# Selecting the top 256 keys of three query tiles by a bitwise threshold search in place of rounds of eight maxima

## The diff under test

For tiles 7, 6 and 5 the 32 rounds are replaced by a search for the 256th largest value, one bit of the float at a time: 32 passes per tile, 96 in all. A pass is a ScalarE activation over the whole tile, Sign(score x sign + trial), with the row's sum accumulated; from the sum VectorE decides in two small instructions whether the bit stays and writes the next trial value (the pass for the sign bit has four). The passes stand in ScalarE's program among the copies of the projections (24 in the k and v part, 72 in the q part); the small instructions stand in VectorE's program between the 64 rounds of tiles 2 and 3, which still run there. Three chains, one per tile, take turns. In the attention steps seven pieces per tile turn the found value into the mask; among keys equal to the threshold a prefix sum (scan) picks the first ones. The 32 rounds of tile 4 are now all within the attention steps. The norm gains of the routing get a buffer of their own, since the scores now stay in use, and the square of the residual rows goes to another buffer for that.

```diff
-        f_gains = score[:, 0:D]
+        f_gains = junk[:, :]
...
-        rounds = [(i, r) for i in range(2, T) for r in range(RPT)]
-        EARLY = 100
-        LAST = H * (T - 1) - 4
+        BITS = (7, 6, 5)
+        NBIT = 32
+        PIECES = 7
+        rounds = [(i, r) for i in range(2, T) for r in range(PIECES if i in BITS else RPT)]
+        EARLY = 2 * RPT
+        passes = [(j, k) for k in range(NBIT) for j in range(len(BITS))]
+        KV_PASSES, Q_PASSES = (4, 4, 4, 4, 4, 4), (11, 11, 10, 10, 10, 10, 10, 0)
...
             plan = [[] for _ in range(NS)]
-            spent, given, s = 0, 0, 0
-            for (i, r), c in zip(rounds[EARLY:], cost):
...
+            for i in range(2, T):
+                todo = [(at, r) for at, r in rounds[EARLY:] if at == i]
+                first = 0 if i == 4 else H * (i - 1) - 4
+                steps = range(first, H * i - 4)
+                room = sum(max(step_of_pe(s) - step_of_dve(s), 10) for s in steps)
+                n, given = 0, 0
+                for s in steps:
+                    given += max(step_of_pe(s) - step_of_dve(s), 10)
+                    while n < len(todo) and (n + 0.5) * room < given * len(todo):
+                        plan[s].append(todo[n])
+                        n += 1
...
+                    sp.wait_ge(k_low, T)
                     sp.dma_start(f_gains, g.dram["ffn_norm_g"][1].partition_broadcast(P)).then_inc(route_loaded, 16)
...
+            todo = iter(passes)
+
+            def count_passes(n):
+
+                for _ in range(n):
+                    j, k = next(todo)
+                    i = BITS[j]
+                    if k == 0:
+                        act.wait_ge(edged, j + 1)
+                        act.activation(bi(i), sc(i), ACT.Sign, accum_out=b_sum[:, j:j + 1]).then_inc(counted[j], 1)
+                    else:
+                        act.wait_ge(tried[j], k)
+                        act.activation(bi(i), sc(i), ACT.Sign, scale=b_sign[:, j:j + 1], bias=b_try[:, j:j + 1],
+                                       accum_out=b_sum[:, j:j + 1]).then_inc(counted[j], 1)
+
             for i in range(KV_EARLY - 1, T):
                 if i >= KV_EARLY:
                     copy_kv(i)
                 copy_k(i - 1)
+                count_passes(KV_PASSES[i - KV_EARLY + 1])
...
                 if i in (2, 3):
                     q_to_high(i - 2)
+                count_passes(Q_PASSES[i])
             copy_q(T - 1)
...
-                        act.wait_ge(squared, i)
-                    else:
-                        act.wait_ge(k_low, T)
-                    act.activation(junk[:, :], h[:, i, :], ACT.Square, accum_out=ssum[:, i:i + 1]).then_inc(squared, 1)
+                        act.wait_ge(f_stored, 16 * i)
+                        act.wait_ge(p_turned, t_no[("hn", i - 1)] + 1)
+                    act.activation(f_hr, h[:, i, :], ACT.Square, accum_out=ssum[:, i:i + 1]).then_inc(squared, 1)
...
+            def update(j, k):
+
+                n, at = P * (BITS[j] + 1), slice(j, j + 1)
+                dve.wait_ge(counted[j], k + 1)
...
+                b = NBIT - 1 - k
+                chain(dve.tensor_scalar(b_hit[:, at].bitcast(I32), b_sum[:, at], b_count[:, at], float(2 ** b), ALU.is_gt, ALU.mult))
+                dve.scalar_tensor_tensor(b_try[:, at].bitcast(I32), b_hit[:, at].bitcast(I32), 2 ** b | (2 ** b >> 1), b_try[:, at].bitcast(I32),
+                                         ALU.bitwise_xor, ALU.bitwise_xor).then_inc(tried[j], 1)
+
+            def finish_bits(i, r):
+
+                s, j, n = sc(i), BITS.index(i), P * (i + 1)
...
+                if r == 0:
+                    dve.wait_ge(tried[j], NBIT)
+                    chain(dve.tensor_scalar(thr, b_try[:, at], -1.0, None, ALU.mult))
+                    chain(dve.scalar_tensor_tensor(bi(i), s, sign, thr.to_broadcast([P, n]), ALU.mult, ALU.is_gt, accum_out=over))
+                elif r == 1:
...
+                    chain(dve.tensor_scalar(bi(i), s, thr, None, ALU.is_gt, ALU.add, accum_out=over))
+                elif r == 2:
+                    chain(dve.tensor_scalar(need, over, -1.0, float(TOPK), ALU.mult, ALU.add))
+                    chain(dve.scalar_tensor_tensor(bi(i), s, thr, bi(i), ALU.is_ge, ALU.add))
+                elif r == 3:
+                    chain(dve.tensor_scalar(s, bi(i), 1.0, None, ALU.is_equal))
+                elif r == 4:
+                    chain(dve.tensor_tensor_scan(s, s, s, 0.0, ALU.add, ALU.max))
+                elif r == 5:
+                    chain(dve.scalar_tensor_tensor(bi(i), s, need, bi(i), ALU.is_gt, ALU.is_ge))
+                else:
+                    chain(dve.tensor_scalar(bi(i), bi(i), -NEG, None, ALU.mult))
+
+            def search(i, r, between=None):
+
+                if i in BITS:
+                    finish_bits(i, r)
+                    return
                 s = sc(i)
                 if r == 0:
                     chain(edge(s, i, INADMISSIBLE))
                 chain(dve.max(max8[:, :], s))
+                if between is not None:
+                    update(*between)
                 chain(dve.match_replace(s, max8[:, :], s, TAKEN))
...
-            for i, r in rounds[:EARLY]:
-                search(i, r)
+            for k in range(NBIT):
+                search(*rounds[2 * k], between=(0, k))
+                search(*rounds[2 * k + 1], between=(1, k))
+                update(2, k)
```

More of the change, by code:

```diff
@@ L737, in attention_block @@
         score = sb("score", [P, offs[T] - offs[2]])
+        junk = sb("junk", [P, D])
         f_hr = ring[:, KT * S:KT * S + D]
         f_hnT = ring[:, KT * S + D:KT * S + 2 * D].rearrange("p (k c) -> p k c", k=KT)
-        f_gains = score[:, 0:D]
+        f_gains = junk[:, :]
         f_wr = w_ki[:, :, :].rearrange("p k n -> p (k n)")[:, 0:KT * NR].rearrange("p (k n) -> p k n", k=KT)
@@ L750, in attention_block @@
         hr = KTd[:, 0:2, :]
-        junk = sb("junk", [P, D])
         ktmp = [junk[:, n * HALF:(n + 1) * HALF].rearrange("p (c q) -> p c q", q=P) for n in range(2)]
@@ L757, in attention_block @@
         kidup = score[:, 2 * T * HD:4 * T * HD]
+        small = st[:, :, :].rearrange("p a b -> p (a b)")
+        b_sign, b_count, b_past, b_sum, b_try, b_hit, b_over, b_at, b_need = (small[:, 3 * q:3 * q + 3] for q in range(9))
         def sc(i):
@@ L771, in attention_block @@
         ki_var = sem("ki_var"); ki_dev = sem("ki_dev"); ki_ready = sem("ki_ready"); ki_turned = sem("ki_turned")
+        counted = [sem(f"counted{j}") for j in range(3)]; tried = [sem(f"tried{j}") for j in range(3)]; edged = sem("edged")
         ki_high = sem("ki_high"); ki_low = sem("ki_low"); dots_done = sem("dots_done"); relu_done = sem("relu_done"); dots_used = sem("dots_used")
@@ L828, in attention_block @@
         RPT = TOPK // 8
-        rounds = [(i, r) for i in range(2, T) for r in range(RPT)]
-        EARLY = 100
-        LAST = H * (T - 1) - 4
+        BITS = (7, 6, 5)
[5 more added lines that the diff above has]
+        KV_PASSES, Q_PASSES = (4, 4, 4, 4, 4, 4), (11, 11, 10, 10, 10, 10, 10, 0)
+        assert sum(KV_PASSES) + sum(Q_PASSES) == len(passes)
         def step_of_pe(s):
@@ L840, in step_of_dve @@
             return 15 * (s // H + 1) + 20 + {0: 145, WO_LAG: 122, MEAN_LAG: 25, NORM_LAG: 150, ROUTE_LAG: 20}.get(s % H if s >= H else None, 0)
-        def cost_of_round(i):
-            return 31 * (i + 1) + 20
         def spread():
-            room = [max(step_of_pe(s) - step_of_dve(s), 10) for s in range(LAST)]
-            cost = [cost_of_round(i) for i, _ in rounds[EARLY:]]
             plan = [[] for _ in range(NS)]
-            spent, given, s = 0, 0, 0
-            for (i, r), c in zip(rounds[EARLY:], cost):
[L852 to L857, removed]
+            for i in range(2, T):
[9 more added lines that the diff above has]
+                        n += 1
+                assert n == len(todo)
             return plan
@@ L1411, in _ @@
                 chain(edge(bi(i), i, -NEG))
-            def search(i, r):
+            for j, i in enumerate(BITS):
+                edge(sc(i), i, INADMISSIBLE).then_inc(edged, 1)
+            chain(dve.memset(b_try, -2.0))
+            def update(j, k):
+                n, at = P * (BITS[j] + 1), slice(j, j + 1)
+                dve.wait_ge(counted[j], k + 1)
+                if k == 0:
+                    chain(dve.tensor_scalar(b_sign[:, at], b_sum[:, at], float(2 * TOPK - 1 - n), 2.0, ALU.is_gt, ALU.mult))
+                    chain(dve.tensor_scalar(b_sign[:, at], b_sign[:, at], -1.0, None, ALU.add))
+                    chain(dve.tensor_scalar(b_count[:, at], b_sign[:, at], float(2 * TOPK - 1 - n), None, ALU.mult))
+                    dve.tensor_scalar(b_past[:, at], b_count[:, at], float(n - 1), 0.5, ALU.add, ALU.mult).then_inc(tried[j], 1)
+                    return
[3 more added lines that the diff above has]
+                                         ALU.bitwise_xor, ALU.bitwise_xor).then_inc(tried[j], 1)
```

(11 more changed lines are left out.)

## What the kernel has to compute

```python
dots = jnp.einsum('bthd,bsd->bths', qi_t, ki).astype(jnp.float32)
score = jnp.einsum('bths,bth->bts', jax.nn.relu(dots), wi_t)
admissible = key_chunk[None, :] <= q_chunk[:, None]      # chunks of 64 keys
score = jnp.where(admissible[None], score, -jnp.inf)
_, idx = lax.top_k(score, top_k)                          # top_k = 256, lower index first among equals
...
logits = jnp.einsum('btngd,btknd->btngk', q_t, k_sel) * (HEAD_DIM ** -0.5)
p = jax.nn.softmax(logits, axis=-1)
o = jnp.einsum('btngk,btknd->btngd', p, v_sel)
```

## Where the time went without the edit

| what | value |
| --- | --- |
| measured time, median of 3 (range) | 2568.9 us (2567.68 to 2573.04) |
| profiled execution: its own time, its span | 2570.48 us, 2568.7 us |
| mean granted TensorE clock over the span | 0.935 of full speed |
| TensorE busy | 2292.6 us, 89% |
| VectorE busy | 2050.6 us, 80% |
| ScalarE busy | 1511.0 us, 59% |
| GpSimd busy | 385.1 us, 15% |
| MAX8 of the search, 192 in all | 171.5 us on VectorE, mean 893 ns |
| MATCH_REPLACE8 of the search, 192 in all | 168.1 us on VectorE, mean 875 ns |
| first layer, before the attention layer | about 0 to 1093 us of the span |
| projections of k, v and q once the scores are done | about 1238 to 1395 us |
| attention steps | about 1395 to 1870 us |

### Its profile

One profiled execution on the slowest core, in us unless ns is written; L12 is line 12 of the kernel. 1 busy time (PEld: TensorE's weight loads), 2 busy tenths in 40 slices (PEclk: granted clock), 3 DMA queues, 4 the chain that ended last, 5 costly groups with the idle time before them and its releaser, 6 DMA issues. The chain is left out here.

```text
span 2568.7 us, 30300 instructions
## 1 busy us (share of the span) xinstructions
PE 2292.6 (89%) x10330; PEld 1701.8 (66%) x10330; DVE 2050.6 (80%) x2538; ACT 1511.0 (59%) x1945; POOL 385.1 (15%) x328
## 2 busy tenths in 40 slices
PE   7999597699999999489999888999948999999991
PEld 4444286588888888355445667788827888888881
DVE  5999853799999998546998688887247999998885
ACT  2454551588888887315322444555517888888872
POOL 0888500100000000200222000000000000000002
PEclk9999798799999999789998799999968999999996
DMA  9200001999999999550002000000039999999995
GB/s 312 84 0 1 11 37 39 372 396 399 401 399 402 399 402 400 212 203 1 1 9 101 25 25 25 26 26 25 9 117 377 401 399 401 399 402 399 402 362 213
DMA packets 230372, 553.07 MB, mean 215 GB/s; under 512 B 15417, under 2 KB 31873, under 8 KB 230048
## 3 DMA queue, kind: packets, MB, share of 16 engines
q1 hardware_dynamic: 213632, 500.30, 51.9%
q0 software_dynamic: 13824, 50.34, 5.1%
q10 hardware_dynamic: 2832, 1.34, 0.2%
HBM read 497.42 MB, written 58.20 MB: 216 GB/s over the span
## 5 line engine op out<-in xcount | busy, mean ns | idle before, releaser
L1980 DVE TENSOR_TENSOR m_ring_low<-ring,m_hw 128x1024 fp32r<-128x1024 f32 x768 | 911.3, 1223 | 79.9 <-ACT m_hw L1714 73.8
L1714 ACT ACTIVATE m_hw<-ring 128x1024 fp32r<-128x1024 f32 x768 | 796.3, 1059 | 197.5 <-PE ps L93 142.3
L91 PE MATMUL ps<-m_hw,m_xhl 128*128 128x512 f32 x1024 | 411.7, 402 | 8.4 <-DVE m_xhl L1996 8.4
L93 PE MATMUL ps<-m_hw,m_xhl 128*128 128x512 f32 x1024 | 406.7, 397 | 0.0
L92 PE MATMUL ps<-m_ring_low,m_xhl 128*128 128x512 f32 x1024 | 405.3, 396 | 0.0
L1673 POOL DMA_INDIRECT m_xg<-hr_dram,m_toku x64 | 68.0, 1063 | 1189.0 <-PE ps L1817 992.2
L91 PEld LDWEIGHTS ps<-m_hw,m_xhl 128*128 128x128 f32 x1024 | 194.3, 190 | 52.3 <-DVE m_xhl L1996 9.6
L463 PE MATMUL ps<-c_hnT,ring 128*128 128x512 f32 x512 | 224.4, 599 | 5.1 <-DMA ring<-in_conv_w_in_dram 3.8
L93 PEld LDWEIGHTS ps<-m_hw,m_xhl 128*128 128x128 f32 x1024 | 193.9, 189 | 45.4
L92 PEld LDWEIGHTS ps<-m_ring_low,m_xhl 128*128 128x128 f32 x1024 | 194.4, 190 | 43.5
L1083 ACT ACTIVATE ring<-ps 128x1024 f32<-128x1024 f32 (+7 forms) x144 | 99.2, 689 | 199.2 <-PE ps L1251 198.7
(11 more groups left out here) (269 smaller groups left out, 3382.1 us busy)
## 6 DMA issues: line engine op xcount, KB each, us to landing
ring<-in_moe_w_gate_dram SPq DMA_DIRECT2D x64, 2048.0 KB, 16.8
ring<-in_moe_w_up_dram SPq DMA_DIRECT2D x64, 2048.0 KB, 17.2
ring<-in_moe_w_down_dram SPq DMA_DIRECT2D x64, 2048.0 KB, 16.1
y_dram<-m_y SPq DMA_DIRECT2D x64, 512.0 KB, 14.6
ring<-in_conv_w_in_dram SPq DMA_DIRECT2D x16, 512.0 KB, 7.4
hr_dram<-ring SPq DMA_DIRECT2D x16, 512.0 KB, 2.6
ring<-in_attn_w_in_dram SPq DMA_DIRECT2D x4, 2048.0 KB, 25.7
y_dram<-in_x_dram SPq DMA_DIRECT2D x15, 512.0 KB, 20.4
```

The costliest lines, as they stand in the source:

```text
L91: pe.matmul(out, a_high, b_high, start=start, stop=False)
L93: return pe.matmul(out, a_low, b_high, start=False, stop=stop)
L1714: act.activation(hw[:, at % AHEAD, :], src, ACT.Copy).then_inc(high, 1)
L1980: dve.tensor_tensor(lowp(u, q), raw(u, q), hw[:, at % AHEAD, :].bitcast(F32), ALU.subtract).then_inc(low, 1)
```

## Timing with the edit

Run time stayed within half a per cent, down by 0.43%.

| | before | after |
| --- | --- | --- |
| median of 10 runs each | 2570.6 us (2567.68 to 2573.04) | 2558.68 us (2556.76 to 2565.67) |
| ratio of the times, 95% interval | | 0.9957 [0.9949, 0.9965], 11 us faster |
| profiled execution, span | 2568.7 us | 2556.6 us |
| mean granted clock over the span | 0.935 | 0.939 |

A forecast was written before the change was run, and what follows sets the result against it. TensorE was taken to set the pace in projections and attention steps, where it also waits for ScalarE's copies. 2568.9 us less 15 gained in the attention steps plus 4 lost at the projections' end gave about 2558, range 2538 to 2573.

The forecast's parts named there:

- VectorE loses some 130 us in the attention steps: Attention steps: 92 rounds (about 209 us) go; tile 4's 32 rounds (55 us) and 21 finishing pieces (about 22 us) come.
- Half of the losses over 300 us, about 15 us gained: Attention steps: half of TensorE's idle and clock losses over the 300 us that carried rounds comes back, about 15 us.
- the two stretches: Attention steps before: 1660 to 1740 us, VectorE at 89%, 12% lost; 1740 to 1830 us, VectorE at 54%, 6.5% lost.
- The evictions held up behind rounds: Attention steps: TensorE waits 30 us for ScalarE's copies, partly because search rounds hold up masked evictions.
- The clock was named as part of the loss: Attention steps, 1660 to 1740 us: TensorE lost 4.8 us to the clock besides 5.0 us idle.
- Three passes take 3.4 us, both engines fit: Projections: 96 passes take 109 us, making ScalarE 140 of 157 us and VectorE 124.
- The last q copy 3 us late, 1 us for a table: End of the projections: last q copy about 3 us late plus 1 us for a function table, 4 us lost.
- The slower case: Passes or hand-overs a fifth dearer, TensorE stands some 20 us after projections, attention gives back 10: 2579 us; slower 0.14.

The follow-up runs named there:

- second execution: Profiled execution of the kernel before, all rounds kept, with 96 Sign passes of fixed scale and bias added on ScalarE, results unused: 2568.74 us, ratio 0.9997.

## Review

### Why the prediction was right, and where its steps missed

The forecast was 2558 us and the kernel measured 2558.7, from 2570.6: 0.9957 of the time before, interval 0.9949 to 0.9965. The main cause is that VectorE's search rounds left the attention steps, in which they held back work that TensorE waits for: with 57 stand-in rounds (two MAX8 each, results unused, 129 us of VectorE in all) put back into those steps the kernel took 2579.8 us. What a round costs depends on where it stands, and the few in the five steps right behind each tile's output product cost the most each: with nine of the stand-ins (21 us) put back there the kernel took 2572.1 us, with twenty (45 us) put back beside the output product 2557.1 us.

1. **"VectorE loses some 130 us in the attention steps": right.** From the first to the last output product its busy time fell from 321 to 197 us, 124 us. The finishing pieces (which turn the found threshold into the mask) were called 22 us and came to some 28. The prefix sum took 2.29 us at 1024 keys where another piece took 1.29, 2.6 us too much over the three tiles; two pieces beside GpSimd's work took 2.3 us more than their like, and the rest are small instructions.

2. **"Half of the losses over 300 us, about 15 us gained": right size, by a share that nothing stood for.** 17.0 us were gained between those products (14.9 against a second execution with the same attention steps as before). The half was a guess, and not a sharp one: half of 12% of 300 us is 18 us, half of the mean loss of the two stretches 14. The sum also spread the gain over all tiles with rounds. The steps of tile 1 gained nothing though VectorE's load fell from 38 to 27 us of 53; the steps of tiles 3, 4 and 5 gained 14.7 us, 9.5 against the second execution. In tile 1 TensorE's longest wait stayed at 2.85 us without the rounds.

3. **The evictions held up behind rounds were named rightly, but the loss was sized by the load, and the place decides.** The forecast compared a stretch with VectorE at 89% and one at 54%, and read the loss as falling with the load. The load does not carry it: 45 us put back beside the 14 us output products cost nothing, 63 us put back in the steps that are neither beside a product nor among the five behind it cost 8.2 us, and 21 us right behind the products cost 13.4. Not all of the 13.4 us speaks for the old rounds: 6.2 us were lost in the steps of tile 6, where the kernel before had lost 1.7. In the steps of tile 3 the five kernels with the old rounds or stand-ins right behind the product took 59.1 to 62.1 us and the three without 56.9 to 58.0, in those of tile 5 68.9 to 72.8 against 66.5 to 67.1. In those five steps a round holds the masked eviction back by up to 2.5 us, the exponential waits, and ScalarE still owes the square and two copies for the next tile (3.2 us) ahead of the copy that TensorE waits for. In the kernel before, TensorE's wait there was 3.01 us in tile 5; after the change it was 1.12 us.

4. **The clock was named as part of the loss, and it is most of the gain.** The same 2450 matmuls were busy 406.7 us before and 394.1 us after, 12.6 us of the 17.0; idle time fell by 4.4 us. (The second execution of the old steps had 403.7 us busy, so 9.6 us of 14.9 were clock.) Behind the 3.01 us wait TensorE had 0.59 of its clock for 8 us, most of that time at 1.2 GHz, and behind the 1.12 us wait it kept 2.4 GHz. The Trainium skill, on the page "TensorE: Matmul & The Clock Gate" (part 1, "What's actually happening"), says that the slow state is the default and activity releases it. The trace agrees in direction: with less idle time the clock stayed at 1.00 from 1587 to 1715 us, where it had been 0.92 and 0.93 in the matching tiles, 4 and 5. In the second execution it was 1.00 and 0.93, so of the two only tile 5's fall came back.

   How idle time turns into a lost clock isn't settled. Behind waits of 3.01 and 3.12 us the clock was 0.59 and 0.79, behind 1.91 and 1.95 us 0.86 and 1.00, each over the next 8 us. With rounds put back only in the steps away from the output products, idle time stayed at 33.3 us (32.9 without them) and busy time still rose to 402.7; with nine behind the products idle time rose to 37.4 us and busy time to 405.6.

5. **"Three passes take 3.4 us, both engines fit": right.** Passes over 1024, 896 and 768 keys took 1240, 1134 and 1025 ns and followed each other within 3.36 us a trio; they waited 4.2 us in all for VectorE's decisions, and 2.4 us ahead of the first. That passes of this number hide is shown apart: 96 with fixed operands, a little shorter, added to the kernel before, gave a ratio of 0.9997 (0.9987 to 1.0007). The Trainium skill, "ScalarE: Activation LUTs" (section "What ACT_TABLE_LOAD costs"), adds about 93 ns for each scale or bias read from memory. The trace agrees: 1056 ns at 1024 keys with both fixed, 1240 ns with both from memory, 184 ns more for two.

6. **"The last q copy 3 us late, 1 us for a table": too much.** The copy of the last q tile began at 1390.8 us instead of 1389.4, or 1.8 us behind the end of TensorE's last product instead of right at it. The end of the projections cost 1.7 us by the first output product, and there was no table load for Sign among the projections. This term was 2 us too dear and the gain of point 2 was 2 us too small. Both misses go the same way, so the profiled pair is 15.3 us apart at the last output product where the forecast has 11. That the final number fits to 1 us is in part luck: the lead was 14.7 us at the first matmul of the last mixture of experts and 12.1 at the end. That last stage took 637.6 us after and 635.0 before with the same code, and 635.2 to 636.5 in the six experiments; why it was longest in the kernel after is open.

7. **The slower case** (passes a fifth dearer, TensorE standing 20 us at the end of the projections) did not come: TensorE stood 4.8 us there instead of 2.9.

### What to carry to other kernels

Work that fills an engine's idle time is free or dear by the instruction it stands ahead of, not by its amount: put it beside a long stretch of the bounding engine (the 14 us products here hid 45 us over the tiles) and keep it out of the steps in which another engine in the chain is late as well. When the bounding engine is TensorE, compare the busy time of equal counts of matmuls before and after; two thirds to three quarters of the gain between the output products was clock (9.6 of 14.9 us and 12.6 of 17.0 in two comparisons), and the list of waits (30.1 us against 28.0) hardly showed it. Compare more than one execution before a gain is given to single tiles: two executions of the same steps differed by up to 3.5 us in one tile. Before pricing load by a ratio of two stretches, look at which steps of the stretch lose the time.

### What the runs showed of the hardware that was not expected

Short waits are enough to cost the clock, but not each time: in the kernel before the longest wait in tile 5 was 3.01 us, and the stretch of 8 us behind it had 0.59 of the clock; its wait of 1.95 us in tile 6 was followed by 8 us at 1.00, and a wait of 1.91 us in tile 5 of the kernel with nine rounds put back by 8 us at 0.86.

A VectorE instruction with two tensor inputs in SBUF took more than twice as long while GpSimd worked. The finishing piece at L1479 took 1.01 us over 768 keys with GpSimd idle and 2.60 us over 896 where it ran into GpSimd's subtraction; a like piece of 896 (L1473) took 1.15 us. VectorE's and GpSimd's timelines of the kernel after:

```profile
1607.34 1.01 DVE L1479 SCALAR_TENSOR_TENSOR a_bias<-a_score,a_st,a_bias 128x768 bf16<-128x768 f32 x1
...
1647.81 1.15 DVE L1473 SCALAR_TENSOR_TENSOR a_bias<-a_score,a_st,a_bias 128x896 bf16<-128x896 f32 x1
...
1672.13 2.60 DVE L1479 SCALAR_TENSOR_TENSOR a_bias<-a_score,a_st,a_bias 128x896 bf16<-128x896 f32 x1
```
```profile
1671.43 5.52 POOL L967 TENSOR_TENSOR a_q_low<-h,a_Q_hl 64x1024 fp32r<-64x1024 f32 x2 [57.10 <-ACT a_Q_hl L1079]
```

GpSimd's two subtractions took 5.52 us there and 4.80 us where nothing met them (at 1609.5 us), so both engines paid. In the kernel with nine rounds put back, pieces of this line took 3.24 us (896 keys) and 3.12 us (1024) beside it. The Trainium skill, "SBUF — State Buffer" (section "SBUF: two separate sides"), has VectorE and GpSimd share a pair of ports that one holds for its whole instruction, against a VectorE instruction with two SBUF inputs among others, where GpSimd's instruction reads SBUF. The trace agrees with that. No run here moved the piece away, so what it costs the kernel is not measured.
